# Start-up and group change of a macaron block on eight cores: filler matmuls, a fixed place for the sums of a half tile, first input on two queues, later input through the queue of the weights

## The edit

The matmuls that nobody reads run on a zeroed tile and stand between A's sums, 0, 0, 0, 2, 1, 2, 0 and 5 of them behind the eight sums. The sums of all of A and of B's left half lose their floating place; those of B's left half stand in the middle of the first gate/up product of A, and there are eight buffers of squares in place of six. A's first transfers and those of B's left half alternate between the SyncE and the ScalarE queue. The input of D and E is issued by GpSimd, just ahead of the fourth and the fifth weight slab of the second group, in place of SyncE behind A's stores. Some priorities of VectorE work are changed.

```diff
-NSQ = 6
-NWARM = 8
+NSQ = 8
+WARM = (0, 0, 0, 2, 1, 2, 0, 5)
...
-        def gu_work(s, slot, t, nf):
+        def gu_work(s, slot, t, nf, halfway=None):
...
                     for kc in range(DC):
+                        if kc == DC // 2 and halfway:
+                            halfway()
...
-                    norm_accum(t, o, late=(12000.0 if len(tiles) > 2 and t is not tiles[0] else 0.0))
+                    norm_accum(t, o, late=(8000.0 if len(tiles) > 2 and t is not tiles[0] else 0.0))
...
+        S.add("dve", lambda e: e.memset(acc[:, 0:WMAX], 0.0), writes=[("acc", "a")], name="zero", cost=300)
...
-        def load_x(t, n=2, eng="sp", after=()):
+        def load_x(t, n=2, eng=("sp",), after=()):
...
-                ops.append(S.add(eng, lambda e, t=t, c=c, n=n, o0=o0: e.dma_start(
+                ops.append(S.add(eng[c // n % len(eng)], lambda e, t=t, c=c, n=n, o0=o0: e.dma_start(
...
-        def norm_by_pe(t, bank, late):
+        def sum_by_pe(t, bank, fill=None):
...
                 S.add("pe", lambda pe, i=i, c=c: pe.matmul(banks[bank][:, 0:W], lhsT=ones[:, :], rhs=sq[:, i, 0:W],
                                                          start=(c == 0), stop=(c == DC - 1)),
-                      reads=[("sq", i), ("ones",)], writes=[("ps", bank)], name="ss", cost=ns_pe(W), floating=True)
-            norm_apply(t, bank, G_FFN1, False, late, 0.0)
-            return i
+                      reads=[("sq", i), ("ones",)], writes=[("ps", bank)], name="ss", cost=ns_pe(W))
+                for k in range(fill[c] if fill else 0):
+                    warm(op)
+
+        def warm(op):
+            S.add("pe", lambda pe: pe.matmul(banks[NROT - 1][:, :], lhsT=ones[:, :], rhs=acc[:, 0:WMAX], start=True, stop=True),
+                  reads=[("acc", "a"), ("ones",)], writes=[("ps", NROT - 1)], name="warm", cost=430.0, extra_deps=[op])
...
+        xa = load_x(A, 2, ("sp", "act"))
+        load_x(B1, 4, ("sp", "act"))
         load_const(gains[:, :, :], gains_d[:, :, :], ("c_gains",), 0, eng="act")
-        xa = load_x(A)
-        load_x(B1, 4)
...
-        last = norm_by_pe(A, float_bank(), -30000.0)
-        for k in range(NWARM):
-            S.add("pe", lambda pe: pe.matmul(banks[NROT - 1][:, :], lhsT=ones[:, :], rhs=sq[:, last, :], start=True, stop=True),
-                  reads=[("sq", last), ("ones",)], writes=[("ps", NROT - 1)], name="warm", cost=430.0)
-        norm_by_pe(B1, float_bank(), -20000.0)
-        table(AF.Silu, "silu", rstd_reg(B1))
+        bank = float_bank()
+        sum_by_pe(A, bank, WARM)
+        norm_apply(A, bank, G_FFN1, False, -30000.0, 0.0)
+
+        def norm_b1():
+            bank = float_bank()
+            sum_by_pe(B1, bank)
+            norm_apply(B1, bank, G_FFN1, False, -20000.0, 0.0)
+            table(AF.Silu, "silu", rstd_reg(B1))
...
-            gu_work(s, get_slab(("gu", 1, s)), t, nf)
+            gu_work(s, get_slab(("gu", 1, s)), t, nf, halfway=norm_b1 if n == 0 else None)
...
-        def end1(t):
-            norm_finish(t, G_FINAL, final=True, step=800.0)
-            if t is A:
-                load_x(Dt, 4)
-                load_x(E, 4)
+        def bring(t, late):
+            load_x(t, 4, ("pool",))
+            initial_norm(t, late=late, step=300.0)
+
         initial_norm(C)
-        down(2, [A, B], end1)
-        gateup(1, [C, Dt, E], 5, hooks={1: lambda: initial_norm(Dt, late=15000.0, step=300.0), 2: lambda: initial_norm(E, late=33000.0, step=300.0)})
+        down(2, [A, B], lambda t: norm_finish(t, G_FINAL, final=True, step=(300.0 if t is A else 800.0)))
+        gateup(1, [C, Dt, E], 5, hooks={3: lambda: bring(Dt, 6000.0), 4: lambda: bring(E, 18000.0)})
...
-        w_out([C, Dt, E], lambda t: norm_finish(t, G_FFN2, late=6000.0, step=700.0))
+        w_out([C, Dt, E], lambda t: norm_finish(t, G_FFN2, late=8000.0, step=300.0))
```

More of the change, by code:

```diff
@@ L779, in load_x @@
                 o0 = t.tok0 * DC + c * t.W
-                ops.append(S.add(eng, lambda e, t=t, c=c, n=n, o0=o0: e.dma_start(
+                ops.append(S.add(eng[c // n % len(eng)], lambda e, t=t, c=c, n=n, o0=o0: e.dma_start(
                     out=x_ap(t, c, n), in_=xT[:, o0:o0 + n * t.W]),
-                    writes=[r for k in range(n) for r in x_reg(t, c + k)], dma_key=("x", t.xslot, t.xcol, c), name="ldx",
+                    writes=[r for k in range(n) for r in x_reg(t, c + k)], dma_key=("x", t.name, c), name="ldx",
                     nbytes=128 * 4 * n * t.W, extra_deps=after if c == 0 else ()))
@@ L795, in norm_by_pe @@
                 i = nxt("sq", NSQ)
-                S.add("act", lambda e, i=i, c=c: e.activation(out=like_x(t, sq[:, i, 0:W]), in_=x_ap(t, c), func=AF.Square),
-                      reads=x_reg(t, c), writes=[("sq", i)], name="sq", cost=ns_act(W))
+                op = S.add("act", lambda e, i=i, c=c: e.activation(out=like_x(t, sq[:, i, 0:W]), in_=x_ap(t, c), func=AF.Square),
+                           reads=x_reg(t, c), writes=[("sq", i)], name="sq", cost=ns_act(W))
                 S.add("pe", lambda pe, i=i, c=c: pe.matmul(banks[bank][:, 0:W], lhsT=ones[:, :], rhs=sq[:, i, 0:W],
                                                          start=(c == 0), stop=(c == DC - 1)),
-                      reads=[("sq", i), ("ones",)], writes=[("ps", bank)], name="ss", cost=ns_pe(W), floating=True)
-            norm_apply(t, bank, G_FFN1, False, late, 0.0)
-            return i
+                      reads=[("sq", i), ("ones",)], writes=[("ps", bank)], name="ss", cost=ns_pe(W))
[4 more added lines that the diff above has]
+                  reads=[("acc", "a"), ("ones",)], writes=[("ps", NROT - 1)], name="warm", cost=430.0, extra_deps=[op])
         A, B, C, Dt, E = tiles
         B1, B2 = B.part("B1", 0, 256, "l"), B.part("B2", 256, 256, "r")
+        xa = load_x(A, 2, ("sp", "act"))
+        load_x(B1, 4, ("sp", "act"))
         load_const(gains[:, :, :], gains_d[:, :, :], ("c_gains",), 0, eng="act")
-        xa = load_x(A)
-        load_x(B1, 4)
         load_slab(("gu", 1, 0), parts=4, after=[xa[GATE]])
@@ L811, in build_program @@
         load_slab(("gu", 1, 2), parts=4)
-        load_x(B2, 4, "pool")
+        load_x(B2, 4, ("pool",))
         load_slab(("gu", 1, 3))
```

## What the kernel has to compute

```python
x = x + 0.5 * swiglu(rms_norm(x, norm_ffn1[l]), ffn1_w_gate[l], ffn1_w_up[l], ffn1_w_down[l])
h = rms_norm(x, norm_mix[l])
proj = h @ w_in[l]                       # v, gate_b, gate_c, u
y_a = gate_b * causal_depthwise_conv3(gate_c * v)
y_b = scale * groupwise_linear(trailing_mean_w(u) - u)      # w = 2, 4, 8, 16
x = x + concat(y_a, y_b) @ w_out[l]
x = x + 0.5 * swiglu(rms_norm(x, norm_ffn2[l]), ffn2_w_gate[l], ffn2_w_up[l], ffn2_w_down[l])
return rms_norm(x, norm_final)
```

## The kernel as it stood

| | before |
|---|---|
| median of 3 runs, us | 1124.31 |
| profiled execution: time / span of its slowest core, us | 1123.98 / 1122.0 |
| TensorE busy, us (share) | 1102.3 (98%) |
| VectorE / ScalarE busy | 37% / 28% |
| share of TensorE in the chain that ended last | 97% |
| TensorE waits: for ScalarE squares at the start / weights / `hb`, us | 10.0 / 1.0 / 0.9 |
| slab of 1024 KB, issue to landing, median us | 12.9 |
| granted TensorE clock, mean of each core | 0.998 to 0.999 |

### One profiled run, no edit

The page is one execution under the profiler, slowest core; times in us unless marked ns, Lnnn a source line. Parts: engine busy times, 40 slices in busy tenths (PEclk is TensorE's granted clock), DMA queues, the critical chain, the costliest instruction groups (busy, mean ns, idle before and its releaser), DMA issues.

```text
span 1122.0 us, 17512 instructions; the slowest of 8 cores (1119.6 to 1122.0 us)
## 1 busy us (share of the span) xinstructions
PE 1102.3 (98%) x6400; PEld 625.7 (56%) x6400; DVE 413.4 (37%) x810; ACT 312.7 (28%) x648; POOL 54.2 (5%) x106
## 2 busy tenths in 40 slices
PE   6999999999999999999999999999999999999997
PEld 2654444444444444444446766675666676666656
DVE  3421111248773123232435222122877732222226
ACT  4411111125543114111225211112355431111123
POOL 3000000000000000000000000000000000000000
PEclk9999999999999999999999999999999999999999
DMA  9993221752752635326492762215708717322123
GB/s 187 185 153 71 53 52 26 117 82 41 123 103 38 117 75 132 55 41 111 82 209 103 119 122 52 53 27 92 122 2 131 134 30 122 64 53 53 27 53 151
DMA packets 20242, 99.93 MB, mean 89 GB/s; under 512 B 2752, under 2 KB 2880, under 8 KB 14144
## 3 DMA queue, kind: packets, MB, share of 16 engines
q0 software_dynamic: 14688, 82.98, 43.8%
q1 hardware_dynamic: 5040, 15.31, 4.0%
q10 hardware_dynamic: 432, 0.54, 0.1%
HBM read 172.32 MB, written 8.42 MB: 161 GB/s over the span
## 4 chain that ended last, share of the span: by engine, by line
PE 97%; DMA 2%; ACT 0%; DVE 0%; issue 0%; POOL 0%; DVEq 0%; SPq 0%; ACTq 0%; POOLq 0%
PE ps L461 88%; PE ps L469 9%; DMA ring<-wst 1%; DMA xs<-xT 1%; PE ps L509 0%; DVE xs L527 0%; ACT sq L483 0%; ACT L516 0%; POOL ring L442 0%; ACT rstd L516 0%; DVE acc L500 0%; DVEq L862 0%; DVE hb L533 0%; ACT rstd L519 0%; DVE xs L614 0%
## 5 line engine op out<-in xcount | busy, mean ns | idle before, releaser
L461 PE MATMUL ps<-hb,ring 128*128 128x512 bf16 (+2 forms) x3800 | 653.0, 334 | 0.0
L461 PEld LDWEIGHTS ps<-hb,ring 128*128 128x128 bf16 x3800 | 371.8, 98 | 275.0
L461 PE MATMUL ps<-hid,ring 128*128 128x512 bf16 (+2 forms) x1864 | 337.5, 343 | 0.0
L557 DVE TENSOR_TENSOR hid<-silu,ps 128x512 bf16<-128x512 f32 (+2 forms) x226 | 128.6, 571 | 415.9 <-PE ps L461 380.7
L461 PEld LDWEIGHTS ps<-hid,ring 128*128 128x128 bf16 x1864 | 182.3, 98 | 152.8
L554 ACT ACTIVATE silu<-ps 128x512 f32<-128x512 f32 (+2 forms) x226 | 113.3, 504 | 439.8 <-PE ps L461 401.0
L483 ACT ACTIVATE sq<-xs 128x512 bf16<-128x512 f32 (+2 forms) x151 | 76.8, 527 | 274.2 <-DVE xs L614 236.5
L614 DVE SCALAR_TENSOR_TENSOR xs<-ps,xs 128x512 f32<-128x512 f32 (+2 forms) x80 | 46.9, 586 | 164.0 <-PE ps L461 160.5
L442 POOL DMA_DIRECT2D ring<-wst x99 | 52.5, 539 | 1017.0 <-PE ps L461 802.3
L469 PE MATMUL ps<-hb,ring 128*128 128x512 bf16 (+2 forms) x456 | 81.1, 331 | 2.2 <-DMA ring<-wst 1.0
L533 DVE SCALAR_TENSOR_TENSOR hb<-xs,gains_sb,rstd 128x512 bf16<-128x512 f32 (+2 forms) x128 | 70.7, 613 | 30.1 <-ACT rstd L519 30.1
(11 more groups left out here) (46 smaller groups left out, 200.9 us busy)
## 6 DMA issues: line engine op xcount, KB each, us to landing
ring<-wst POOLq DMA_DIRECT2D x47, 1024.0 KB, 12.9
ring<-wst POOLq DMA_DIRECT2D x32, 704.0 KB, 7.0
xs<-xT SPq DMA_DIRECT2D x12, 512.0 KB, 9.8
ring<-wst POOLq DMA_DIRECT2D x8, 768.0 KB, 10.2
outT<-xs SPq DMA_DIRECT2D x12, 512.0 KB, 8.7
ring<-wst POOLq DMA_DIRECT2D x12, 256.0 KB, 16.6
xs<-xT SPq DMA_DIRECT2D x2, 528.0 KB, 9.9
outT<-xs SPq DMA_DIRECT2D x4, 264.0 KB, 2.1
```

The costliest lines, as they stand in the source:

```text
L461: ins = pe.matmul(banks[bank][:, 0:W], lhsT=l, rhs=r, start=(i == 0), stop=(i == n - 1))
L557: S.add("dve", lambda e, si=si, bu=bu, W=W, t=t, f=f: e.tensor_tensor(out=hid_ap(t, f), in0=silu[:, si, 0:W], in1=banks[bu][:, 0:W], op=AL ...
```

## Forecast, written ahead of the run

TensorE, busy 98% of the span and 97% of the last chain, bounds the kernel; gains only at the start and where D begins: 1124.3 - 0.5 - 1.7 + 0.3 = 1122.4 us, range 1119.5 to 1126.5.

## Measured

Run time went up by 0.61%.

| | before | after |
|---|---|---|
| median, us | 1124.27 (10 runs) | 1131.54 (9 runs) |
| ratio after / before, 95% interval | | 1.0061 [1.0048, 1.0074] |
| profiled execution: time / span of its slowest core, us | 1123.98 / 1122.0 | 1129.83 / 1128.1 |
| TensorE busy, us | 1102.3 | 1103.3 |
| share of TensorE in the chain that ended last | 97% | 94% |

The medians count every run, four of ten and three of nine of them in a slower state of the chip, and the ratio the others alone, whose medians are 1123.8 and 1130.8 us. By the ratio some 6.9 us are lost. They are not lost on all cores: the spans before lie between 1119.6 and 1122.0 us, the spans after, in the view of the cores (span, mean granted clock), between 1119.8 and 1128.1.

What follows compares the result with a forecast made beforehand.

Steps and rivals of the forecast that it cites:

- I add 0.3 us: Second group: loss allowed for the fifth weight slab, queued behind E's input and beside B's stores.
- The fourth slab, estimated near 578: Second group: slab issued behind D's input, to land near 578 us; C uses it near 584.
- the way to slower: Group change: A's stores land only near 573, fourth and fifth slabs come late, TensorE waits some 6 us: 1129 us.
- D's crawl: Where tile D begins: its first twelve matmuls take 3.52 us, 2.0 us of it lost waiting for `hb`.
- the 1.7 us: Where tile D begins: gain from issuing D's input earlier, with an earlier norm, out of 2.0 us lost.
- the product still stops for the same quarter: Start: A's first product may begin a microsecond earlier but still waits for the first slab's third quarter.
- 0.5 us of gain for the two queues: Start: two queues bring the transfer the weights wait for forward; counted 0.5 us, at most 1.5.

## Afterwards

### Why the prediction was wrong

The forecast was 1122.4 us, 1.9 us faster; measured were 1131.54, slower by a ratio of 1.0061 [1.0048, 1.0074], or 6.9 us. The main cause is at the change of groups: D's and E's inputs were put ahead of the fourth and fifth weight slab in one queue, behind a wait for A's stores. With this half of the change alone the kernel took 1127.65 us against 1123.53. The fifth slab landed 27.6 us after its issue, at 596.3 on the slowest core, and C wanted it near 592. The rest, 2.9 us, is the start: alone it took 1126.47.

**The step that failed: "I add 0.3 us" for the fifth slab.** The forecast saw the queue. It took the fourth slab to land 12.9 us after its issue, the median over the kernel, and gave the fifth no landing time, only this term. But the queues fill only some 48% of the DMA engines' time over the whole span. Between 561 and 596 us the DMA share on the slowest core was 0.83 to 1.07 in every 5 us: D's and E's input, three slabs and B's stores all had to pass. The fourth slab, estimated near 578, landed at 567.1 + 14.4 = 581.5, in time; the fifth, behind E's input too, took twice the median. TensorE met the delay first at the sum of E's squares, which stands eight matmuls ahead of the slab's use: there it stood 4.33 us, in part because E's last squares stood behind other work on ScalarE. When E's sum was moved behind C's work, TensorE waited 4.61 us for the fifth slab itself and the time stayed at 1130.70; when the two slabs were put ahead of the inputs, it fell to 1126.42, that of the changed start alone. This shows the order of the transfers as the cause, not the place of the sum. The size of the stall, "some 6 us" and 1129 us, stood in the forecast as the way to slower: 4.33 us of waiting and 2.3 us of half clock were measured. That the sizes agree is luck, for its reason, A's stores landing only near 573, did not come about: D's and E's input, which wait for them, were issued from 564 to 568.

**The step that held, but on the wrong cores.** That an earlier input would end D's crawl, its first matmuls waiting for `hb`, was right, and worth more than the 1.7 us: from C's first matmul to E's the kernel takes 55.4 us before and 53.0 on a core that does not wait. With the group change alone four cores ended at 1117.2 to 1118.7 us. The metric is the slowest core, and four others waited; they had D's first input issued at 562 to 563 us, the others at 558 to 559. Which cores wait is no accident: of cores 0 and 1, 2 and 3, 4 and 5, 6 and 7 it is one of each two. Over 16 executions of the change, of the group change alone and of the change with E's sum moved, the spans show one late core in 60 of 64 such pairs, two in four, and never none (late is 1125.1 us and more, with the group change alone 1120.4); in each of the 11 pairs of the three profiled executions that have one, it is the core that reached C later. So the gain of the other core of each pair never showed in the time. What the two cores of a pair share, no run shows.

**The step that failed at the start: "the product still stops for the same quarter".** The forecast held the unread matmuls and the order of the sums harmless, since A's first product would wait for the third quarter of the first weight slab in any case, and counted 0.5 us of gain for the two queues; the start lost 2.9. It took the start from the chain of the one core that the page shows. There the product waited 1.0 us for weights; on the seven other cores of the same trace that wait was 0 to 0.5 us, and the path was input, squares, sums, Ln, `hb`. On this path the changes that were held harmless lay squarely: on two queues A's four transfers land in pairs, the last four squares run in a row, and the last ends at 14.33 us in place of 13.19 in the mean; then the sums, in fixed order among unread matmuls of up to 0.43 us each, hold Ln back from 14.40 to 16.97. With the input on one queue Ln came at 14.23 and the time at 1124.50, and what was left of the loss stood on three cores whose granted clock was near 0.5 in the first product; with the unread matmuls behind the sums it came at 15.99 and the time at 1125.21. The half microsecond that two queues were to bring the weights forward was 0.2: the first slab's issue moved from 8.86 to 8.68 us in the mean of the eight cores of the changed start. The Trainium skill, "DMA: Bandwidth & Descriptors", section "Issuing engines are not separate DMA queues", says that transfers of all issuing engines run on the same 16 DMA engines and interleave. The traces agree: the first square began 2.5 us later, at 8.15 for 5.68, and the second piece's squares followed it without a gap, so the two pieces had come side by side.

### What to carry to other kernels

Before a transfer is moved into a queue, list what then stands behind it, and when each of those is needed; where the DMA engines are full, time their landing by the bytes that must pass first, not by a median over the kernel. A matmul that waits for late data blocks everything behind it on TensorE, but moving it helps only if what follows is not late for the same reason. Where the slowest core counts, read the limiting wait on all cores before calling a part of the start hidden.

### What the runs showed of the hardware

- Splitting ordered input over two queues made its first piece land later and its last no sooner: first square at 8.15 us and last square's end at 14.33, against 5.73 and 12.74 with one queue in the same kernel.
- A transfer of 16 KB issued on ScalarE's queue behind three of 512 KB landed 15.4 us after its issue, and 5.0 us when it was alone on that queue, on the same core.
- After 4.33 us without work TensorE's granted clock was 0.50 over the next 3.6 us, and 40 matmuls took 11.08 us for 8.80; on a core that waited 1.1 us for a slab, the 31 matmuls behind it took 7.07 us, 0.23 each, with no such loss. The length of the wait alone does not tell: in the run with E's sum moved, a core that waited 3.36 us fell to a mean of 0.54 from 597 to 600 us, and one that waited 3.38 us stayed at 1.00.
- With the group change, lateness went by pairs of cores (0 and 1, 2 and 3, and so on): one of the two was late in 60 of 64 pairs, both in four.
